# A delta-rule scan by groups of four heads: each group's outputs normalised and turned within the next group's steps, and the branch products reordered

## The diff under test

The tail of a group (squares, scaling, turning, product with the gate) is no longer done between two groups. ScalarE squares the outputs of group n within steps 0 and 1 of group n+1, VectorE scales them after step 1, TensorE turns them and VectorE merges them in step 3. The next group's first product waits for the last addition to the outputs (`o_added`), and the loads of the next records for the last output product (`av_ready`). The turned outputs go to other parts of the banks. The loop over pairs of groups is written out on TensorE, ScalarE and VectorE. In the branch stage the order within four products is Hyena, Hyena, delta, delta, with the host's weights reordered to match; the first of them runs ahead of the last group's turning. Cut below: the unused buffer `tmp_g` and an index of `etot` without the loop register.

```diff
@@ -244,6 +244,11 @@
         recs = [[area(at, 2048) for at in ats] for ats in ((R0, R0 + 2048, HT0 + 4096, HT0 + 14336),
                                                            (HT0 + 6144, HT0 + 8192, HT0 + 10240, HT0 + 12288))]
         invs = [area(at, 4, 1024).rearrange("p u (q t w i) -> p u q t w i", q=2, t=2, w=2) for at in (HT0, R0 + 20480)]
+
+        def out_at(grp, u, t):
+
+            return bank[4 + u][:, t * P:(t + 1) * P] if grp == 3 else bank[2 * u + t][:, (3 - t) * P:(4 - t) * P]
+
         att = area(R0 + 28672, 4, 512).rearrange("p u (t w i) -> p u t w i", t=2, w=2)
         state = area(SC0, 8, P)
         r_in = area(SC0 + 1024, 4, P)
...
@@ -394,7 +398,7 @@
             sp.wait_ge(sem("bd_zero"), 3)
             inverses_in(1)
             for grp in range(2, 4):
-                sp.wait_ge(sem("o_merged"), 5 + 4 * (grp - 1))
+                sp.wait_ge(sem("av_ready"), 16 * (grp - 1))
                 inverses_in(grp)
 
             with sp.Fori(0, 8) as i:
@@ -689,7 +693,13 @@
             convolve(3, 1, True)
 
             pe.wait_ge(sem("inv_used"), 25)
-            with pe.Fori(0, 2) as i:
+            def turn_out(grp, u):
+                pe.wait_ge(sem("o_normed"), grp * 8 + (2 * u + 2))
+                for t in range(2):
+                    m = nc.tensor.transpose(out_at(grp, u, t), o_acc[:, 2 * u + t, :], const("ident"))
+                m.then_inc(sem("o_turned"), 1)
+
+            for i in range(2):
                 for r in range(2):
                     grp = i * 2 + r
                     pe.wait_ge(sem(f"inv_in{r}"), 512 * i + 512)
@@ -713,10 +723,13 @@
                                 for d in range(2):
                                     m = mm(A[HF[hf[d]], P:2 * P], qT(u, t * P + hf[d] * CH), state[:, 2 * u + d, :], start=True, stop=True)
                             m.then_inc(sem("ks_ready"), 1)
+                            if g == 3 and grp:
+                                turn_out(grp - 1, u)
                         for u in range(4):
 
                             if g == 0:
-                                pe.wait_ge(sem("o_merged"), 5 + grp * 4)
+                                if grp:
+                                    pe.wait_ge(sem("o_added"), grp * 32)
                                 rhs = recs[r][u][:, 1280 + T * P:1280 + (T + 1) * P]
                             else:
                                 pe.wait_ge(sem("r_done"), grp * 28 + ((g - 1) * 4 + u + 1))
@@ -743,20 +756,24 @@
                                     k_tok = recs[r][u][hh, 768 + T * P:768 + (T + 1) * P]
                                     m = mm(bank[2 * u + d][:, (2 + d) * P:(3 + d) * P], k_tok, v_tail[hh, u, :], start=True, stop=True)
                                 m.then_inc(sem("upd_ready"), 1)
-                    for u in range(4):
-                        pe.wait_ge(sem("o_normed"), grp * 8 + (2 * u + 2))
-                        for t in range(2):
-                            m = nc.tensor.transpose(bank[2 * u + 1][:, (2 + t) * P:(3 + t) * P], o_acc[:, 2 * u + t, :], const("ident"))
-                        m.then_inc(sem("o_turned"), 1)
-
             pe.sem_inc(sem("br_proj"), 4)
+
+            def branches(i, s):
+                weights_in(s, i + 24)
+                pe.wait_ge(sem("br_used"), 1 + i * 4 + s)
+                wide(s, s, yhT if s < 2 else zsT).then_inc(sem("br_proj"), 1)
+
+            pe.wait_ge(sem("o_added"), 4 * 32)
+            branches(0, 0)
+            for u in range(4):
+                turn_out(3, u)
+            branches(0, 1)
             pe.wait_ge(sem("o_merged"), 5 + 16)
-            with pe.Fori(0, 8) as i:
+            branches(0, 2)
+            branches(0, 3)
+            with pe.Fori(1, 8) as i:
                 for s in range(4):
-                    weights_in(s, i + 24)
-
-                    pe.wait_ge(sem("br_used"), 1 + i * 4 + s)
-                    wide(s, s, (zsT, yhT)[s % 2]).then_inc(sem("br_proj"), 1)
+                    branches(i, s)
 
             pe.wait_ge(sem("mods_diag"), 16)
             with pe.Fori(0, 4) as i:
@@ -944,28 +961,36 @@
                         act.wait_ge(sem("prod_done"), n * 24 + (1 + 12 * o))
                         af(Fr[:, f, :], bank[4 + f][:, :], ACT.Copy).then_inc(sem("spec_copied"), 1)
                         af(Fi[:, f, :], bank[6 + f][:, :], ACT.Copy).then_inc(sem("spec_copied"), 1)
-            with act.Fori(0, 2) as i:
-                for r in range(2):
-                    grp = i * 2 + r
-                    for g in range(8):
-                        q, s = g // 4, g % 4
-                        T = 2 * (1 - q) + (0, 1, 1, 0)[s]
-                        for u in range(4):
-                            h = i * 8 + (4 * r + u)
-                            B = bank[2 * u + 1][:, 0:P]
-                            act.wait_ge(sem("vn_ready"), grp * 32 + (g * 4 + u + 1))
-                            if g < 7:
-                                af(v_tail[:, u, :], B, ACT.Copy, scale=mixed[:, 4 + s // 2, T, bass.ds(h, 1)]
-                                   ).then_inc(sem("vtail_done"), 1)
-                            if q:
-                                af(v_new[:, u, :], B, ACT.Copy).then_inc(sem("vn_done"), 1)
+            def squares(grp, u):
+                act.wait_ge(sem("o_added"), grp * 32 + (24 + 4 + u + 1))
+                for t in range(2):
+                    af(o_sq, o_acc[:, 2 * u + t, :], ACT.Square, accum_out=o_ss[:, 2 * u + t:2 * u + t + 1]
+                       ).then_inc(sem("o_ss"), 1)
+                    act.wait_ge(sem("o_ss"), grp * 9 + (2 * u + t + 1))
+
+            def deviations(grp):
+                af(o_ss, o_ss, ACT.Sqrt, bias=eps6[:, 0:1], scale=1.0 / DK).then_inc(sem("o_ss"), 1)
+
+            for grp in range(4):
+                for g in range(8):
+                    q, s = g // 4, g % 4
+                    T = 2 * (1 - q) + (0, 1, 1, 0)[s]
                     for u in range(4):
-                        act.wait_ge(sem("o_added"), grp * 32 + (24 + 4 + u + 1))
-                        for t in range(2):
-                            af(o_sq, o_acc[:, 2 * u + t, :], ACT.Square, accum_out=o_ss[:, 2 * u + t:2 * u + t + 1]
-                               ).then_inc(sem("o_ss"), 1)
-                            act.wait_ge(sem("o_ss"), grp * 9 + (2 * u + t + 1))
-                    af(o_ss, o_ss, ACT.Sqrt, bias=eps6[:, 0:1], scale=1.0 / DK).then_inc(sem("o_ss"), 1)
+                        h = 4 * grp + u
+                        B = bank[2 * u + 1][:, 0:P]
+                        act.wait_ge(sem("vn_ready"), grp * 32 + (g * 4 + u + 1))
+                        if g < 7:
+                            af(v_tail[:, u, :], B, ACT.Copy, scale=mixed[:, 4 + s // 2, T, h:h + 1]).then_inc(sem("vtail_done"), 1)
+                        if q:
+                            af(v_new[:, u, :], B, ACT.Copy).then_inc(sem("vn_done"), 1)
+                    if grp and g < 2:
+                        squares(grp - 1, 2 * g)
+                        squares(grp - 1, 2 * g + 1)
+                        if g == 1:
+                            deviations(grp - 1)
+            for u in range(4):
+                squares(3, u)
+            deviations(3)
             act.sem_inc(sem("mods_done"), 4)
             with act.Fori(0, 4) as i:
                 for j in range(4):
@@ -1233,6 +1258,7 @@
             v.memset(hbuf, 0.0).then_inc(sem("hpads"), 1)
             dve.sem_inc(sem("hy_tap"), 22)
             dve.sem_inc(sem("o_merged"), 5)
+            dve.sem_inc(sem("br_used"), 4)
 
             for m_, x in enumerate((neg_eg, eg, etail)):
                 for w_ in range(2):
@@ -1345,7 +1371,24 @@
             products(3, 0, False)
             products(3, 1, True)
             dve.wait_ge(sem("mixed_done"), 1)
-            with dve.Fori(0, 2) as i:
+            def normalize_out(grp):
+                dve.wait_ge(sem("o_ss"), grp * 9 + 9)
+                v.reciprocal(o_ss, o_ss).then_inc(sem("o_rstd"), 1)
+                dve.wait_ge(sem("o_rstd"), grp + 1)
+                for u in range(4):
+                    for t in range(2):
+                        oa = o_acc[:, 2 * u + t, :]
+                        ts(oa, oa, o_ss[:, 2 * u + t:2 * u + t + 1], None, ALU.mult).then_inc(sem("o_normed"), 1)
+
+            def merge_out(grp, u):
+                dve.wait_ge(sem("o_turned"), 1 + grp * 4 + (u + 1))
+                z_ = zsT[:, 4 * grp + u, :].rearrange("p (c n) -> p c n", c=NCH)
+                for t, zz in ((0, z_[:, 0::3, :]), (1, z_[:, 1:3, :])):
+                    m = stt(zz, out_at(grp, u, t).rearrange("p (c n) -> p c n", c=2), dn_nw[:, 0:1], zz,
+                            ALU.mult, ALU.mult)
+                m.then_inc(sem("o_merged"), 1)
+
+            for i in range(2):
                 for r in range(2):
                     grp = i * 2 + r
                     dve.wait_ge(sem(f"rec_in{r}"), 64 * i + 64)
@@ -1357,10 +1400,12 @@
```

(51 more changed lines are left out.)

## The program it belongs to

```python
def step(s, inp):                       # one chunk of one head and direction
    q_i, k_i, u_i, w_i, g_i, a_i = inp
    v_new = u_i - w_i @ s
    o = (q_i * exp(g_i)) @ s + a_i @ v_new
    s = s * exp(g_last) + (k_i * exp(g_last - g_i)).T @ v_new
    return s, o

def merge_branches(o_dn, proj, y_hy, norm_w, w_pa, w_ph, w_out):
    z = proj[..., OFF_Z:OFF_AB]
    o = rms_norm(o_dn, norm_w) * silu(z)
    gates = sigmoid(proj[..., OFF_GATE:])
    merged = gates[..., :D] * (o @ w_pa) + gates[..., D:] * (y_hy @ w_ph)
    return merged @ w_out
```

## Where the time went without the edit

| | |
|---|---|
| time, median of 3 runs | 3765.43 us (3764.56 to 3767.25) |
| the profiled execution's own time | 3766.11 us |
| its span | 3764.5 us |
| PE busy in the span | 2286.3 us (61%) |
| DVE busy | 2472.6 us (66%) |
| ACT busy | 358.9 us (10%) |
| scan, 1693 to 1903 us: PE, DVE, ACT busy | 168.13, 137.85, 66.40 us; granted clock 0.90 |
| branch stage, 1903 to 2127 us: PE, DVE busy | 223.97, 25.49 us; granted clock 0.99 |

### One profiled run, no edit

The page is one execution under the profiler, slowest core; times in us unless marked ns, Lnnn a source line. Parts: engine busy times, 40 slices in busy tenths (PEclk is TensorE's granted clock), DMA queues, the critical chain, the costliest instruction groups (busy, mean ns, idle before and its releaser), DMA issues.

```text
span 3764.5 us, 32037 instructions
## 1 busy us (share of the span) xinstructions
PE 2286.3 (61%) x9670; PEld 1559.1 (41%) x9670; DVE 2472.6 (66%) x3389; ACT 358.9 (10%) x831; POOL 1230.0 (33%) x751
## 2 busy tenths in 40 slices
PE   8999999999999999988889997500000000000000
PEld 1475555557888886446678636500000000000000
DVE  0135676766996123556620106989999999999998
ACT  0122222222000000003300101000000000000000
POOL 0000111111000001001200000068888887888884
PEclk9999999999999999999899999855555555555555
DMA  9434666667444442013234433479999999999997
GB/s 368 152 122 168 231 230 230 230 230 274 160 178 167 146 156 76 20 45 119 69 145 156 167 111 145 156 298 422 422 422 422 422 421 401 422 422 422 422 422 299
DMA packets 145975, 930.65 MB, mean 247 GB/s; under 512 B 35073, under 2 KB 35362, under 8 KB 38118
## 3 DMA queue, kind: packets, MB, share of 16 engines
q0 software_dynamic: 92352, 652.39, 42.6%
q1 hardware_dynamic: 53548, 277.34, 20.4%
HBM read 902.34 MB, written 27.33 MB: 247 GB/s over the span
## 4 chain that ended last, share of the span: by engine, by line
PE 47%; DVE 17%; issue 14%; POOL 13%; DMA 6%; DVEq 0%; POOLq 0%; ACT 0%; SPq 0%; ACTq 0%
PE bank L477 17%; PE bank L538 15%; POOL arena L1718 13%; PE bank L778 3%; DVE arena L1256 3%; DVE arena L1253 3%; DMA arena<-peer_v_in,arena 3%; PE bank L448 2%; DVE arena L1571 2%; DMA arena<-peer_u_in,arena 2%; PE bank L650 2%; DVE arena L1578 1%; PE bank L724 1%; DMA arena<-w_ada_in 1%; PE bank L680 1%
## 5 line engine op out<-in xcount | busy, mean ns | idle before, releaser
L477 PE MATMUL bank<-arena 128*128 128x256 f32 x4608 | 1006.9, 380 | 6.9 <-DVEq L1417 4.9
L477 PEld LDWEIGHTS bank<-arena 128*128 128x128 f32 x4608 | 875.5, 191 | 128.2 <-DVEq L1417 5.3
L1718 POOL DMA_INDIRECT arena<-peer_u_in,arena x256 | 533.4, 2084 | 693.8 <-DVE arena L1544 572.9
L1578 DVE SCALAR_TENSOR_TENSOR arena<-arena 128x2048 f32<-128x2048 f32 x256 | 602.0, 2352 | 36.7 <-DMA arena<-peer_v_in,arena 7.3
L1571 DVE CUSTOM_DVE_ANT_0 arena<-arena 128x2048 f32<-128x2048 f32 x256 | 586.9, 2293 | 45.8 <-DMA arena<-peer_u_in,arena 26.9
L1718 POOL DMA_INDIRECT arena<-peer_v_in,arena x256 | 546.4, 2134 | 99.7 <-issue 79.7
L538 PE MATMUL bank<-arena 128*128 128x512 f32 (+1 forms) x1536 | 556.3, 522 | 0.0
L538 PEld LDWEIGHTS bank<-arena 128*128 128x128 f32 x1536 | 290.7, 190 | 258.8 <-issue 241.8
L1179 DVE CUSTOM_DVE_ANT_0 arena<-arena 128x2048 f32<-128x2048 f32 x64 | 146.6, 2291 | 139.4 <-DMA arena<-w_ada_in 139.4
L1642 POOL DMA_DIRECT2D arena<-w_ada_in x64 | 34.4, 538 | 615.7 <-DVE arena L1179 423.2
L1281 DVE TENSOR_SCALAR arena<-arena 128x256 f32<-128x256 f32 (+1 forms) x48 | 16.9, 352 | 205.5 <-PE bank L618 135.5
(11 more groups left out here) (250 smaller groups left out, 2187.6 us busy)
## 6 DMA issues: line engine op xcount, KB each, us to landing
arena<-w_in_in SPq DMA_DIRECT2D x144, 1024.0 KB, 4.8
arena<-w_ada_in POOLq DMA_DIRECT2D x64, 1024.0 KB, 5.1
arena<-w_ada_in SPq DMA_DIRECT2D x16, 2048.0 KB, 10.2
arena<-w_branch_in SPq DMA_DIRECT2D x32, 1024.0 KB, 4.7
rec_scr<-arena POOLq DMA_DIRECT2D x16, 1024.0 KB, 4.6
arena<-rec_scr POOLq DMA_DIRECT2D x16, 1024.0 KB, 7.5
arena<-w_out_in SPq DMA_DIRECT2D x8, 2048.0 KB, 8.7
arena<-w_q_in SPq DMA_DIRECT2D x16, 1024.0 KB, 4.8
```

Of the source, the lines that this page charges most:

```text
L477: m = mm(bank[b][:, 0:SEQ], wring[:, slot, k, :], src[:, k, 0:SEQ], start=(k == 0), stop=(k == KT - 1))
L1578: stt(y_acc[:, t, :], ring[:, e % 8, :], coef[:, e:e + 1], y_acc[:, t, :], ALU.mult, ALU.add).then_inc(sem("ring_used"), 1)
L1718: pool.indirect_dma_start(ring[:, e % 8, :], None, a[table], bass.IndirectOffsetOnAxis(ap=ids[:, e:e + 1].bitcast(U32), axis=0)).then_inc( ...
```

## Timing with the edit

Faster: a run takes 0.74% less time than it did.

The changed kernel took 3739.32 us (median of 4 runs, 3735.16 to 3741.08) against 3766.34 us for the kernel before in the same comparison: a ratio of 0.9926, 95% interval 0.9909 to 0.9943, so 27 us or 0.7% faster. The profiled executions differ by 25.0 us of span (3764.5 to 3739.5).

A forecast was written before the change was run, and what follows sets the result against it. The prediction took one dependent chain through TensorE, ScalarE and VectorE as the bound, not any engine's share. Scan 15 us (27 freed less 12 given back) plus end 4 us made 19 off 3765.4: 3746 us, range 3738 to 3755.

The forecast's parts named there:

- What the changes of group free: Scan, three changes of group: 25 of 34 us go, plus 2.4 at the late third group; 27 us freed.
- the opening: Next group's first matmuls, scaling and update at a change of group: about 2.9 of the 11.3 us stay.
- What is given back in the steps: VectorE ahead of the residuals of steps 2 and 3: scaling 1.8 us, products 2.15, 4 a change, 12 in all.
- The net of the move in the scan: Whole scan: 27 us freed less 12 us given back, so 15 us faster.
- the jump back of the loop: Second change of group: the next group opened 2.4 us later (idle 5.30 against 2.91); this goes too.
- The end: Start of the branch stage: weights issued 6 us earlier, the transposes' 2 us between products; 4 us faster.
- The way to slower: Unrolled groups as new code: 24 further steps each stalling 2.4 us add 58 us, 3804 us; chance of slower 0.03.

## Review

### Why the prediction was right in kind and too small

Forecast were 19 us, 3746 us, faster; measured were 27 us, 3739.32 us, near the low end of the range of 3738 to 3755. The main cause is the one named: the tail of a group left the changes of group and the last one left the start of the branch stage. With the loop written out and nothing moved, the kernel took 3755.57 us; with the move and the new branch stage as well, 3739.32 us. So 16 of the 27 us come from what was moved. The other 10 come from the writing out of the loop, which the forecast had counted at 2.4. These 8 us are the distance between forecast and result: the range held a gain that the forecast had for the most part no term for, and that is luck.

- **What the changes of group free.** Forecast: 27 us, three times 11.3 less 2.9, and 2.4 for the late third group. Measured: the three gaps from last addition to first state copy were 11.32, 12.43 and 11.31 us and are 1.82 each: 29.6 us. Two sizes were off. The second gap was 1.1 us longer than the first and not 2.4: its opening was late, but no table load stood ahead of its reciprocal, which waited 3.16 us in place of 4.44. And the 2.9 us left for the opening was too much; it had been read in a stretch with a granted clock of 0.56 before, and after the change the same opening lies in one with 1.00. That the clock makes the whole difference was not tried. The two stretches, before and after (length, busy us of PE, weight loads, DVE, ACT and POOL, then clock, transfers' share, GB/s):

```profile
1737.00:1747.00 10.00, 4.38 (x20) 3.55 (x22) 3.93 (x17) 4.69 (x16) 2.18 (x4) 0.56 0.04 11
...
1734.00:1742.00 8.00, 7.43 (x78) 5.49 (x76) 5.17 (x22) 5.14 (x25) 7.11 (x12) 1.00 0.34 80
```

- **What is given back in the steps.** Forecast: 4 us a change, 12 in all, since VectorE has no slack ahead of the residuals. Right in kind. Measured: the groups that carry another's tail take 44.57, 43.58 and 42.45 us against 38.59 for the one that carries none, so 14.8 us. The last (3.9 us) is about the sum of VectorE's added work, 1.8 us of scaling and 2.1 of products. ScalarE's squares hide, as forecast: at the second and third change the reciprocal does not wait. The first two groups give back more, 6.0 and 5.0 us. At the first, the square root needs a table load of 1.28 us that the forecast did not have, and the reciprocal waits 1.18 us for it. Behind both the granted clock is 0.83, and VectorE's next wait is 1.69 and 2.13 us in place of 1.01.
- **The net of the move in the scan.** Against the kernel that is only written out, first copy to last addition fell from 187.03 to 174.65 us, 12.4: the changes of group freed 26.3 and the steps gave back 13.9. The forecast's 25 less 12, without the loop's term, is 13: this part was right, and its two small misses nearly cancel.
- **The step that failed: what the loop costs.** The forecast named one late opening of 2.4 us as "the jump back of the loop" and took the steps to be unchanged. With the loop written out alone the kernel took 3755.57 us, 10.4 less. The two traces show 10.5: 5.6 us in the four groups, 3.3 in the three changes and 1.6 ahead of the first state copy. Three things were missed. First, the steps themselves: 39.83 us for the first group, 38.58 with all three engines written out, 39.06 with VectorE alone, 39.33 with ScalarE alone, 39.81 with TensorE alone. Second, ScalarE's table loads. The timeline of ScalarE in the scan before has four:

```profile
1694.03 1.28 ACT L958 ACT_TABLE_LOAD   x1 [20.93 <-PE bank L724]
1738.94 1.28 ACT L968 ACT_TABLE_LOAD   x1
1797.14 1.28 ACT L958 ACT_TABLE_LOAD   x1 [6.74 <-PE bank L724]
1843.27 1.28 ACT L968 ACT_TABLE_LOAD   x1
```

  Each pass through the loop loads a table at its first copy and again at its first square root; written out, one load is left, at the first square root. They lay on the chain. The one at 1694.03 stands between TensorE's first new values and the first state copy: that copy waited 3.42 us, and 2.07 with ScalarE alone written out. A reciprocal behind a load waited 4.44 us, one without 3.16. Third, the late third opening was not the jump alone: VectorE waits 5.30 us there before, 3.60 with TensorE alone written out, 4.69 with ScalarE alone and 3.04 with all three.
- **The end.** Forecast: 4 us, weights issued 6 us earlier, transposes 2 us in between. Measured: issued 6.2 us earlier against the last addition, transposes 1.04 us. With the old branch stage put back alone the kernel took 3743.28 us, 4.0 more with intervals that overlap, and the stretch from last addition to the end of the products 234.07 us in place of 228.44, where kernels with the old stage differ among themselves by 1.8.
- **The way to slower.** New code at every step was feared to stall like the third opening. No such stall shows: the group of the changed kernel that carries no tail is 1.2 us shorter than before.

The Trainium skill states in "ScalarE activation tables: per-element evaluation and per-set limits", section "Table sets in the compiler and the runtime", that the back end places table loads per block. The four loads with the loop and the one without agree with that.

### What to carry to other kernels

In a chain of short dependent steps, look for work at the seam between two rounds that the next round does not need, and let the next round start first; count what it costs again inside the steps, engine by engine, for it is not free when the engine that takes it has no wait just there. Look at a loop on each engine as a cost of its own: what is loaded or worked out anew in each pass can lie on the chain. And issue the next stage's transfers as soon as their memory is free, not when the last stage's results are finished.

### What the runs showed of the hardware

- A loop whose factors and counts hang on a register cost about 0.1 us at two hand-overs: VectorE's wait ahead of the state updates was 1.12 us with the loop and 1.02 without, and ScalarE started 0.62 us after TensorE's first new value with it and 0.53 without. With TensorE alone written out VectorE's wait stayed at 1.13. Whether the address or the count costs this was not tried.
- A table load is 1.28 us of ScalarE in the trace, and the next instruction starts when it ends: load at 1742.18, square root at 1743.47. The Trainium skill, "ScalarE: Activation LUTs", section "What ACT_TABLE_LOAD costs", gives 1283 ns for the load, which the trace agrees with, and a drain of 1380 ns for every switch besides, which does not show here: the load follows the last square's read-out (1741.97, 0.19 us) by 0.02 us.
- The granted clock differed between two like places: behind the second and the third scaling TensorE had waited 1.63 us each time, and the stretch had 0.83 in one and 1.00 in the other. The transfers differed too: their share was 0.71 in the first of the two and 0.07 in the other. What the clock follows there the runs do not settle.
